# Two 256-column matmuls, one per request, in place of each 512-column matmul of the four down projections

## The chip, the core and the metric

The kernel runs on one core of one Trainium2 chip. The metric is the device time of one execution in microseconds (us), of which lower is better. TensorE (PE) does the matmuls, and every matmul has a weight load of its own, which the profile lists as a separate engine row, PEld. VectorE (DVE) and ScalarE (ACT) prepare operands and empty the accumulators, GpSimd (POOL) does a little elementwise work, and SyncE (SP) issues the loads of weights from memory.

## What is computed

A two-layer encoder trunk is applied to two requests of 256 tokens and 1024 channels each, with shared weights. Cut to what matters here:

```python
def swiglu(x, wg, wu, wd):
    return (jax.nn.silu(x @ wg) * (x @ wu)) @ wd

for layer in range(2):
    x = x + 0.5 * swiglu(rmsnorm(x, g[layer, 0]), wg[layer, 0], wu[layer, 0], wd[layer, 0])
    x = x + mixer(rmsnorm(x, g[layer, 1]))      # layer 0: pooling and Hyena; layer 1: attention
    x = x + 0.5 * swiglu(rmsnorm(x, g[layer, 2]), wg[layer, 1], wu[layer, 1], wd[layer, 1])
```

The inner width of a SwiGLU is 2816. There are four SwiGLUs, and so four down projections `... @ wd`, each from 2816 to 1024 channels.

## The kernel before

**Layout.** Channels lie on the 128 partitions and tokens along the free dimension. The 512 columns of every activation are the 256 tokens of the first request followed by the 256 of the second. A projection therefore multiplies a 128 x 128 block of weights by 128 x 512 activations and adds into one PSUM bank of 512 float32 columns.

**Three products per block.** Both operands are kept as a high and a low part of type float32r (`wh`, `wl` for weights, `hh`, `hl` for the activations of a down projection, `xh`, `xl` for those of the up projections and the others). The helper `three` (lines 831 to 836) issues, for one block k, weight-high by activation-high (line 832), weight-high by activation-low (line 835) and weight-low by activation-high (line 836). Lines 832 and 835 name the same weight block, and each has a load of its own in the trace.

**Units.** A "unit" (function `unit`, lines 852 to 879) is one pass over the blocks of one weight tile. In a down projection the 22 blocks of an output chunk of 128 channels are done in two units of 11, which add into one bank; a unit is thus 33 matmuls, a down projection 16 units, and the four of them 64. The two banks 0 and 1 take turns between output chunks (`unit_bank`). Between the first and second matmul of the last block of a chunk, `three` makes PE wait (`between`) until DVE has emptied the bank that the next chunk will use.

**Order around a unit.** SP loads the raw weights of a unit (line 255). When the unit two places earlier is finished, ACT copies them to `wh` (`split_high`, line 288), DVE subtracts to get `wl` (`split_low`, line 295), and PE waits for that at the start of the unit (line 863). After a chunk's second unit DVE adds half the bank to the residual `x` (line 655), ACT scales and squares it (lines 335, 337) and DVE makes the low part and adds the squares (lines 584, 592). The stages are called up0, down0, w_in, w_out, up1, down1, up2, down2, qkv, w_o, up3 and down3; down0 also carries three small matmuls of the Hyena filter (line 906), and down3 transposes the result for the output (line 922).

**Other matmuls named below.** Attention scores (lines 937 to 939) are float32r matmuls of 64 rows and 256 columns, two heads at a time on the two halves of the rows, each with its own weight load. Sums of squares per head (line 970) are float32 matmuls of 2 columns. The inverse transform of the Hyena mixer (line 1138) is float32 with 256 columns; a float32 matmul stands in the trace as two records, each with a load, and runs its columns twice per record.

Of the kernel before, what the change touches and what calls it, by code (L numbers as in the profile page):

```python
# [29 lines left out]
SEQ = 256  # L30
NSEQ = 2
# [67 lines left out]
def build_trunk(nc, a, y_prompt, y_sample):  # L99
# [17 lines left out]
    with ExitStack() as ctx:  # L117
        def sb(name, shape, dt=F32, where=ctx):
            return where.enter_context(nc.sbuf_tensor(name, shape, dt))
# [8 lines left out]
        wh = [sb(f"wh{s}", [P, KF // 2, P], F32R) for s in range(2)]  # L128
        wl = [sb(f"wl{s}", [P, KF // 2, P], F32R) for s in range(2)]
# [17 lines left out]
        def region(rows):  # L147
            own = ExitStack()
            got = [sb(*r, where=own) for r in rows]
            own.close()  # L150
            return got

        hh, hl = region([("hh", [P, KF, TOK], F32R), ("hl", [P, KF, TOK], F32R)])
# [30 lines left out]
        wh, wl = wh + [wh2], wl + [wl2]  # L184
# [59 lines left out]
        @block.sync  # L244
        def _(sp):
            for n in range(4):
                half = slice(n // 2 * (D // 2), (n // 2 + 1) * (D // 2))
                sp.dma_start(xrow[:, n % 2 * 2:n % 2 * 2 + 2, half],
                             (a["x_sample"] if n % 2 else a["x_prompt"])[0].rearrange("(t p) c -> p t c", p=P)[:, :, half])\
                  .then_inc(x_in[n], 16)  # L250

            def load(ph, i):
                for j in range(ph.per):
                    sp.wait_ge(low, ph.unit(i, j) - 2 + LOW_CREDIT)
                    sp.dma_start(raw[j][:, 0:ph.kt, :], unit_source(ph, i, j)).then_inc(raw_in[j], 16)

            for ph in phases:
                if ph.name == "w_in":
                    for i in range(ph.iters):
                        load(ph, i)  # L260
                else:
                    with sp.Fori(0, ph.iters) as i:
                        load(ph, i)
# [565 lines left out]
        @block.tensor  # L829
        def _(pe):  # L830
            def three(out, w, k, b, hi, lo, at, start, stop, between=None):
                pe.matmul(out, wh[w][:, k, :], hi[:, at, :], start=start, stop=False)  # L832
                if between:
                    pe.wait_ge(*between)
                pe.matmul(out, wh[w][:, k, :], lo[:, at, :], start=False, stop=False)  # L835
                return pe.matmul(out, wl[w][:, k, :], hi[:, at, :], start=False, stop=stop)  # L836
# [15 lines left out]
            def unit(ph, i, j, waits=None, hooks={}, ks=None):  # L852

                w = split_place(ph, i, j)[0]
                half = ph.name.startswith("down")
                first = not half or j % 2 == 0
                ends = j in ph.groups_at
                hi, lo = ((hh, hl) if half else (ah, al) if ph.name == "w_out" else (oh, ol) if ph.name == "w_o"
                          else (xh, xl))
                b = unit_bank(ph, i, j)  # L860
                ks = ks or range(ph.kt)
                if ks[0] == 0:
                    pe.wait_ge(low, ph.unit(i, j) + 1 + LOW_CREDIT)
                if ks[0] == 0 and first and (ph.name == "qkv" or isinstance(i, int) and i == 0 and j == 0):
                    pe.wait_ge(*bank_read(ph, i, j))

                after = None
                if ph.name != "qkv" and ends:
                    after = bank_read(ph, i + (j + 1) // ph.per, (j + 1) % ph.per)
                for k in ks:  # L870
                    if k in hooks:
                        hooks[k]()
                    if waits and waits[k]:
                        pe.wait_ge(*waits[k])
                    last = three(bank[b][:, :], w, k, b, hi, lo, k + (KF // 2 if half and j % 2 else 0),
                                 start=first and k == 0, stop=ends and k == ph.kt - 1,
                                 between=after if k == ph.kt - 1 else None)
                if ks[-1] == ph.kt - 1:
                    last.then_inc(unit_done, 1)
# [10 lines left out]
            for d in range(KD):  # L890
# [5 lines left out]
                for t in range(TT):  # L896
                    last = pe.transpose(bank[d][:, t * P:(t + 1) * P], xrow[:, t, d * P:(d + 1) * P], ident)
# [142 lines left out]
            for ph in phases:  # L1040
# [61 lines left out]
                if name == "w_in":  # L1102

                    pe.wait_ge(filt_done, 8)
                    for n in range(4):
# [3 lines left out]
                        for t in range(2):  # L1109
                            last = pe.matmul(bank[4 + n][:, :], dft[:, cs, t, m * P:(m + 1) * P],  # L1110
                                             (hdif if cs else hsum)[:, t, :], start=(t == 0), stop=(t == 1))
                        last.then_inc(kf_mm, 1)

                    for n in range(4):
                        s, m = n // 2, n % 2
# [4 lines left out]
                        for cs in range(2):  # L1120
                            for t in range(2):
                                last = pe.matmul(bank[4 + 2 * (n % 2) + cs][:, :], dft[:, cs, t, m * P:(m + 1) * P],  # L1122
                                                 ut[:, 2 * s + t, :], start=(t == 0), stop=(t == 1))
# [9 lines left out]
                    for c in range(KH):  # L1133
                        for s in range(NSEQ):
                            if c == 0:
                                pe.wait_ge(spec_done, 4 * (s + 1))
                            for k in range(4):
                                last = pe.matmul(bank[4 + c][:, s * SEQ:(s + 1) * SEQ],  # L1138
                                                 spec[:, s, k // 2, k % 2, c * P:(c + 1) * P], idft[:, k, :],
                                                 start=(k == 0), stop=(k == 3))  # L1140
# [125 lines left out]
```

## Time and profile before

| quantity | value |
|---|---|
| median of the 2 runs shown | 1911.08 us (1910.95 to 1911.2) |
| span of the profiled execution, first to last instruction | 1909.3 us |
| what lies around the span, median less span | 1.8 us |
| PE busy | 1887.2 us, 99% of the span, 8579 matmul records |
| PEld busy | 1537.3 us, 81% |
| DVE, ACT, POOL busy | 921.8, 647.1, 79.7 us |
| mean granted TensorE clock | 0.998 of 2.4 GHz |

No separate time of the profiled execution is listed, so its span is set beside the median of the runs; the two differ by 1.8 us. Matmuls are pipelined and the end of each is modelled: a record of 0.39 us overlaps the next one, which starts 0.227 us after it. What a matmul costs is therefore read from start to start, or from the length of a stretch divided by the matmuls in it, and not from the mean duration.

### The profile page before, as it was taken

The page shows a single profiled execution, that of the slowest core. Times are in us where ns is not written, and L with a number is a line of the kernel's source. Part 1 is how long each engine was busy: PE and PEld are TensorE (multiplying, and loading weights), DVE is VectorE, ACT ScalarE, POOL GpSimd, SP SyncE. Part 2 cuts the span into 40 slices and gives each one's busy share as a digit, 9 for nine tenths or more (in the row PEclk, how much of TensorE's full clock was granted, in tenths as well). Part 3 has the DMA queues.
Part 4 walks back from the last instruction along what each step waited for, and adds up shares of the span by engine and source line. Part 5 has one row for each costly group of instructions (what it writes and reads, how often), then busy time and mean ns, then how long its engine had stood idle before and what let it go on. Part 6 is the DMA issues. An engine that isn't in the chain of part 4 may idle for free.

```text
span 1909.3 us, 23383 instructions
## 1 busy us (share of the span) xinstructions
PE 1887.2 (99%) x8579; PEld 1537.3 (81%) x8579; DVE 921.8 (48%) x1166; ACT 647.1 (34%) x859; POOL 79.7 (4%) x63
## 2 busy tenths in 40 slices
PE   6999999999999999999999999999999999999999
PEld 5888888878688888888888888888777788888887
DVE  6444444366555444433544443336776654444321
ACT  4333332233243333322333232225656533333221
POOL 2000000012300000000000000001111000000000
PEclk9999999999999999999999999999999999999999
DMA  6333333243033333333233334323222133333331
GB/s 174 92 98 99 99 105 101 81 133 92 30 91 97 99 97 91 113 97 97 78 99 99 97 91 120 91 83 94 64 82 83 55 100 93 94 99 103 112 107 52
DMA packets 349165, 180.34 MB, mean 94 GB/s; under 512 B 12922, under 2 KB 347525, under 8 KB 349126
## 3 DMA queue, kind: packets, MB, share of 16 engines
q1 hardware_dynamic: 333504, 169.89, 30.6%
q10 hardware_dynamic: 15622, 9.93, 2.0%
q8 instruction: 24, 0.39, 0.1%
q14 instruction: 15, 0.12, 0.0%
HBM read 177.70 MB, written 3.93 MB: 95 GB/s over the span
## 4 chain that ended last, share of the span: by engine, by line
PE 98%; DVE 1%; DMA 0%; ACT 0%; issue 0%; ACTq 0%
PE bank L832 31%; PE bank L836 30%; PE bank L835 30%; PE bank L957 1%; PE bank L1138 1%; PE bank L1122 1%; PE bank L970 1%; PE bank L948 1%; DVE xl L584 0%; DMA vrow<-in_v_params 0%; PE bank L978 0%; PE bank L1110 0%; PE bank L937 0%; PE bank L885 0%; PE bank L1088 0%; PE bank L922 0%
## 5 line engine op out<-in xcount | busy, mean ns | idle before, releaser
L295 DVE TENSOR_TENSOR wl<-raw,wh 128x1024 fp32r<-128x1024 f32 (+1 forms) x296 | 393.4, 1329 | 685.5 <-ACT wh L288 684.1
L832 PE MATMUL bank<-xh,wh 128*128 128x512 f32 x1728 | 682.6, 395 | 6.7 <-DVE xl L584 6.7
L835 PE MATMUL bank<-xl,wh 128*128 128x512 f32 x1728 | 674.0, 390 | 0.0
L836 PE MATMUL bank<-xh,wl 128*128 128x512 f32 x1728 | 673.5, 390 | 0.0
L288 ACT ACTIVATE wh<-raw 128x1024 fp32r<-128x1024 f32 (+1 forms) x296 | 333.7, 1127 | 515.4 <-PE bank L836 515.0
L832 PEld LDWEIGHTS bank<-xh,wh 128*128 128x128 f32 x1728 | 324.8, 188 | 85.9 <-issue 12.9
L836 PEld LDWEIGHTS bank<-xh,wl 128*128 128x128 f32 x1728 | 325.0, 188 | 68.6
L835 PEld LDWEIGHTS bank<-xl,wh 128*128 128x128 f32 x1728 | 325.1, 188 | 66.4 <-issue 1.4
L832 PE MATMUL bank<-hh,wh 128*128 128x512 f32 x704 | 274.9, 391 | 0.0
L836 PE MATMUL bank<-hh,wl 128*128 128x512 f32 x704 | 274.0, 389 | 0.0
L835 PE MATMUL bank<-hl,wh 128*128 128x512 f32 x704 | 273.9, 389 | 0.0
L832 PEld LDWEIGHTS bank<-hh,wh 128*128 128x128 f32 x704 | 132.2, 188 | 28.1 <-issue 1.2
L836 PEld LDWEIGHTS bank<-hh,wl 128*128 128x128 f32 x704 | 132.2, 188 | 27.6
L835 PEld LDWEIGHTS bank<-hl,wh 128*128 128x128 f32 x704 | 132.2, 188 | 27.3
L353 ACT ACTIVATE hh<-ua 128x512 f32 (+1 forms) x88 | 55.6, 632 | 247.3 <-DVE ua L620 247.3
L349 ACT ACTIVATE ga<-ga 128x512 f32<-128x512 f32 x88 | 55.7, 632 | 165.9 <-DVE ga L610 165.9
L622 DVE TENSOR_TENSOR hl<-ua,hh 128x512 f32 (+1 forms) x88 | 61.0, 693 | 79.2 <-ACT hh L353 79.2
L335 ACT ACTIVATE xh<-x,vec 128x512 fp32r<-128x512 f32 (+1 forms) x48 | 34.7, 723 | 132.4 <-DVE x L655 125.2
L610 DVE TENSOR_TENSOR ga<-bank,rbc 128x512 f32<-128x512 f32 x100 | 68.4, 684 | 8.9 <-PE bank L836 8.8
L610 DVE TENSOR_TENSOR ua<-bank,rbc 128x512 f32<-128x512 f32 x88 | 60.2, 684 | 12.1 <-PE bank L836 12.1
L620 DVE TENSOR_TENSOR ua<-ga,ua 128x512 f32<-128x512 f32 x88 | 60.9, 692 | 5.8 <-DVE ua L610 0.5
L584 DVE SCALAR_TENSOR_TENSOR xl<-x,vec,xh 128x512 fp32r<-128x512 f32 (+1 forms) x48 | 40.6, 856 | 37.1 <-ACT xh L335 37.1
(144 smaller groups left out, 1023.4 us busy)
## 6 DMA issues: line engine op xcount, KB each, us to landing
raw<-in_ffn_w_gate SPq DMA_DIRECT2D x88, 512.0 KB, 3.8
raw<-in_ffn_w_up SPq DMA_DIRECT2D x88, 512.0 KB, 3.9
raw<-in_ffn_w_down SPq DMA_DIRECT2D x64, 704.0 KB, 4.5
raw<-in_w_qkv SPq DMA_DIRECT2D x24, 512.0 KB, 3.8
raw<-in_w_in_ab SPq DMA_DIRECT2D x16, 512.0 KB, 3.9
raw<-in_w_out_ab SPq DMA_DIRECT2D x8, 512.0 KB, 3.6
raw<-in_w_o SPq DMA_DIRECT2D x8, 512.0 KB, 3.6
braw<-bias_by_column ACTq DMA_DIRECT2D x16, 192.0 KB, 3.8
```

The source lines that it names most:

```text
L288: act.activation(wh[w][:, 0:ph.kt, :], raw[r][:, 0:ph.kt, :], ACT.Copy).then_inc(high, 1)
L295: dve.tensor_tensor(wl[w][:, 0:ph.kt, :], raw[r][:, 0:ph.kt, :], wh[w][:, 0:ph.kt, :].bitcast(F32), ALU.subtract).then_inc(low, 1)
L335: act.activation(xh[:, bass.ds(d, 1), :], x[:, bass.ds(d, 1), :], ACT.Copy, scale=col(V_NORM + norm * KD + d)).then_inc(xh_done, 1)
L349: act.activation(g[:, :], g[:, :], ACT.Silu).then_inc(silu_done, 1)
L353: act.activation(hh[:, bass.ds(f, 1), :], u[:, :], ACT.Copy).then_inc(hh_done, 1)
L584: dve.scalar_tensor_tensor(out=xl[:, bass.ds(d, 1), :], in0=x[:, bass.ds(d, 1), :], scalar=col(V_NORM + norm * KD + d), in1=xh[:, bass.ds( ...
L610: dve.tensor_tensor(out, src, r, ALU.mult).then_inc(evac, 1)
L620: dve.tensor_tensor(u[:, :], g[:, :], u[:, :], ALU.mult).then_inc(h_done, 1)
L622: dve.tensor_tensor(hl[:, bass.ds(f, 1), :], u[:, :], hh[:, bass.ds(f, 1), :].bitcast(F32), ALU.subtract).then_inc(hl_done, 1)
L832: pe.matmul(out, wh[w][:, k, :], hi[:, at, :], start=start, stop=False)
L835: pe.matmul(out, wh[w][:, k, :], lo[:, at, :], start=False, stop=False)
L836: return pe.matmul(out, wl[w][:, k, :], hi[:, at, :], start=False, stop=stop)
```

## The change

`three` gets a second form for the down projections, which are the calls with `hi` equal to `hh`. It goes over the two requests, and for each issues the three products on that request's 256 columns. All other projections keep the 512-column form.

```diff
             def three(out, w, k, b, hi, lo, at, start, stop, between=None):
+                if hi is hh:
+                    for s in range(NSEQ):
+                        cols = slice(s * SEQ, (s + 1) * SEQ)
+                        pe.matmul(out[:, cols], wh[w][:, k, :], hi[:, at, cols], start=start and s == 0, stop=False,
+                                  skip_group_check=True)
+                        if between and s == 0:
+                            pe.wait_ge(*between)
+                        pe.matmul(out[:, cols], wh[w][:, k, :], lo[:, at, cols], start=False, stop=False,
+                                  skip_group_check=True)
+                        last = pe.matmul(out[:, cols], wl[w][:, k, :], hi[:, at, cols], start=False, stop=stop,
+                                         skip_group_check=True)
+                    return last
                 pe.matmul(out, wh[w][:, k, :], hi[:, at, :], start=start, stop=False)
                 if between:
                     pe.wait_ge(*between)
```

## Rows read from the trace of the kernel before

**Rows 1.** The page, busy time by engine, and the chain that ended last.
```profile
PE 1887.2 (99%) x8579; PEld 1537.3 (81%) x8579; DVE 921.8 (48%) x1166; ACT 647.1 (34%) x859; POOL 79.7 (4%) x63
...
PE 98%; DVE 1%; DMA 0%; ACT 0%; issue 0%; ACTq 0%
```

**Rows 2.** The four down stages: us, then each engine's busy time (records), clock, DMA.
```profile
265.24:387.36 122.12, 122.12 (x536) 99.46 (x535) 49.13 (x61) 32.05 (x34) 0.00 (x0) 1.00 0.32 94
803.18:922.86 119.68, 119.68 (x529) 99.13 (x528) 41.47 (x40) 30.91 (x31) 0.00 (x0) 1.00 0.33 96
1163.13:1282.81 119.68, 119.68 (x530) 99.13 (x528) 41.46 (x40) 30.91 (x31) 0.00 (x0) 1.00 0.33 96
1781.14:1904.21 123.07, 123.07 (x557) 101.67 (x555) 30.67 (x25) 25.43 (x23) 0.00 (x0) 1.00 0.32 91
```

**Rows 3.** Costliest groups on the page: a down projection's matmuls and loads.
```profile
L832 PE MATMUL bank<-hh,wh 128*128 128x512 f32 x704 | 274.9, 391 | 0.0
...
L832 PEld LDWEIGHTS bank<-hh,wh 128*128 128x128 f32 x704 | 132.2, 188 | 28.1 <-issue 1.2
L836 PEld LDWEIGHTS bank<-hh,wl 128*128 128x128 f32 x704 | 132.2, 188 | 27.6
L835 PEld LDWEIGHTS bank<-hl,wh 128*128 128x128 f32 x704 | 132.2, 188 | 27.3
```

**Rows 4.** Timeline inside down1: start us, length us, engine, line, operation.
```profile
810.21 0.39 PE L835 MATMUL bank<-hl,wh 128*128 128x512 f32 x1
810.21 0.19 PEld L836 LDWEIGHTS bank<-hh,wl 128*128 128x128 f32 x1
810.43 0.39 PE L836 MATMUL bank<-hh,wl 128*128 128x512 f32 x1
810.44 0.19 PEld L832 LDWEIGHTS bank<-hh,wh 128*128 128x128 f32 x1
810.66 0.39 PE L832 MATMUL bank<-hh,wh 128*128 128x512 f32 x1
```

**Rows 5.** Timeline of ACT and DVE in down1, around the end of a chunk.
```profile
818.34 1.38 ACT L288 ACTIVATE wh<-raw 128x1408 fp32r<-128x1408 f32 x1 [6.10 <-PE bank L836]
...
819.75 1.63 DVE L295 TENSOR_TENSOR wl<-raw,wh 128x1408 fp32r<-128x1408 f32 x1 [5.85 <-ACT wh L288]
821.30 0.69 DVE L655 SCALAR_TENSOR_TENSOR x<-bank,x 128x512 f32 x1
```

**Rows 6.** Timeline of PE, float32: 64 records of 2 x 256 columns.
```profile
505.56 13.98 PE L1138 MATMUL bank<-idft,spec 128*128 128x256 f32 x64
```

**Rows 7.** Timeline of PEld and PE: loads for matmuls of 2 columns.
```profile
1375.34 0.97 PEld L970 LDWEIGHTS bank<-cst,sqk 128*128 128x128 f32 x8
...
1375.37 1.03 PE L970 MATMUL bank<-cst,sqk 128*128 128x2 f32 x8
```

**Rows 8.** Timeline of PE: attention scores, then 512-column matmuls.
```profile
1387.68 0.39 PE L937 MATMUL bank<-kh,qh 64*128 64x256 f32 x2
1387.90 0.29 PE L938 MATMUL bank<-kl,qh 64*128 64x256 f32 x2
1388.02 0.29 PE L939 MATMUL bank<-kh,ql 64*128 64x256 f32 x2
1388.14 0.28 PE L937 MATMUL bank<-kh,qh 64*128 64x256 f32 x2
1388.25 0.29 PE L938 MATMUL bank<-kl,qh 64*128 64x256 f32 x2
1388.37 0.28 PE L939 MATMUL bank<-kh,ql 64*128 64x256 f32 x2
1388.59 0.50 PE L832 MATMUL bank<-xh,wh 128*128 128x512 f32 x1
1388.93 0.40 PE L835 MATMUL bank<-xl,wh 128*128 128x512 f32 x1
...
1390.10 0.39 PE L832 MATMUL bank<-xh,wh 128*128 128x512 f32 x1
```

**Rows 9.** Timeline of PEld in the same scores.
```profile
1387.90 0.19 PEld L939 LDWEIGHTS bank<-kh,ql 64*128 64x128 f32 x2
1388.02 0.20 PEld L937 LDWEIGHTS bank<-kh,qh 64*128 64x128 f32 x2
```

## The prediction

> **What bounds the kernel now.** The page's busy times come first: PE is busy for 99% of the span, and the chain that ended last is PE for 98% [rows 1]. Nothing waits for memory or for another engine except at the start, so what changes is what PE itself needs. The next view is the busy time in the stretches of the four down stages [rows 2]. Down1 and down2 hold 528 matmuls of the projection each and take 119.68 us: 0.2267 us per matmul, with PE busy all the time, at a clock of 1.00, which is the level of 2.4 GHz. Down0 and down3 are longer by the filter matmuls and the transposes and have the same 528. Then the groups of instructions [rows 3]: 704 matmuls for each of the three lines, 2112 in all, each with a load of its own, also where lines 832 and 835 load the same block twice running. Loads are not merged now, so the reader may count on a load for every matmul after the change as well. Last the timeline [rows 4]: a matmul starts 0.22 to 0.23 us after the one before, and the load for the next matmul starts within 0.01 us of the start of the current one. The load lies wholly beside the running matmul. At 2.4 GHz 512 columns take 0.2133 us, so 0.0133 us of each 0.2267 is something besides columns.
>
> **The change part by part.** It removes 2112 matmuls of 512 columns and adds 4224 of 256, with 2112 more loads. Columns, operands and results stay as they were, and no instruction of another engine is added. Removed: 2112 x 0.2267 = 478.7 us of PE's time. Added: 4224 times P, the time from one 256-column matmul with its load to the next. The change is worth 2112 x (2P - 0.2267). No down projection of the trace has 256 columns, so P is bounded from both sides.
>
> - Half of today's matmul: if the 0.0133 us grows with the columns, P = 0.1133 us and the change costs nothing.
> - The load alone: matmuls of two columns hide nothing and leave the engine to the loads. Eight loads of 128 columns take 0.97 us by the first start and the last end, and one record 0.19, so they follow each other every (0.97 - 0.19) / 7 = 0.111 us [rows 7]. This is the floor: P = 0.111, a gain of 2112 x (0.2267 - 0.222) = 10 us. The columns alone would let it go lower: 64 records of 512 streamed columns take 13.98 us, (13.98 - 0.38) / 63 = 0.216 each, 0.108 per 256 columns [rows 6].
> - The nearest row: the scores are float32r matmuls of 256 columns, each with a 128-column load on its own rows. Pairs of heads run side by side, and from the second to the last pair four steps take 1388.37 - 1387.90 = 0.47 us, 0.1175 us a step [rows 8]. In them a load starts with the running matmul as well and is over before the next one [rows 9]. P = 0.1175 costs 2112 x (0.2350 - 0.2267) = 17.5 us.
> - The whole 0.0133 us per matmul whatever its columns: P = 0.1067 + 0.0133 = 0.120 us, which costs 2112 x 0.0133 = 28 us.
>
> I take 0.1175, because that row has the same type, the same columns and a load per matmul. It differs in having 64 rows and two matmuls side by side. One more row points the same way: after the scores, five 512-column matmuls follow each other every (1390.10 - 1388.93) / 5 = 0.234 us, twice 0.117, and not every 0.2267 [rows 8]. Where PE has just run short matmuls, float32r is a little slower than in a long even stream, and a stage of short matmuls may stay in that state.
>
> What the trace lets us weigh against a page: the load's row is 0.111 us and the stream's 0.108 per 256 columns [rows 6, 7], so one all but fills the other. The Trainium skill, in "TensorE: Matmul & The Clock Gate", section Back-to-back issue gap, has a warm matmul follow the last after its columns at 2.4 GHz plus about 2.5 ns, and in section LDWEIGHTS a load take its columns at 1.2 GHz. By these, 512 columns would take 215.8 ns, 256 columns 109.2 ns and a load 106.7 ns, and the split would cost 2112 x 2.6 ns, some 5 us (an estimate from that page). The trace disagrees with the first of these figures, at 226.7 ns for 512 float32r columns.
>
> Beside PE: a unit's weights are split early enough. In down1 a unit ends at 818.14 (two units of 7.48 us after 803.18), ACT's copy starts at 818.34, DVE's subtraction ends at 821.38 [rows 5], and the unit that needs them starts at 825.62. That is 4.2 us of cover, and it grows with a longer unit (66 x 0.1175 = 7.76 us against 7.48). The wait `between` is now passed with five 256-column matmuls left instead of two of 512, 0.13 us earlier; DVE's read of a bank ends at 821.99 [rows 5], and the bank's next use is 11 us later. Behind that wait only PE's own matmuls queue. Both cost nothing. The loads from memory are issued on the same events and have the same cover. Nothing is late next, for no stall goes away.
>
> The profiled execution spans 1909.3 us, and 17.5 us more makes 1926.8; the median of the runs lies 1.8 us above the span, so the forecast for a run is 1928.6 us.
>
> **The rivals.** *Free split*: the 0.0133 us goes with the columns, P = 0.1133, time 1911. For it: the 0.0133 us could be the reading of 4-byte columns at full rate, since float32, which passes over its columns twice, takes 0.216 us for 512 streamed columns [rows 6]. Against it: the scores at 0.1175 [rows 8].
>
> *A fixed cost per matmul*: P = 0.120, time 1911.1 + 28 = 1939. For it: if the weight swap costs the 0.0133 us, each half pays it. Against it: the scores do better than 0.120.
>
> *The load no longer fits beneath the matmul* (the slower side): a matmul of 256 columns offers 0.107 us of cover, and a load's record lasts 0.188 us [rows 3]. If the next matmul had to wait for the end of that record, counted from the start of the running matmul, P would be 0.19 and the stage would take 4224 x 0.19 = 803 us, 324 more: time 2235. It decides as soon as the uncovered part is over 0.009 us per matmul: 2% is 38.2 us, over 4224 matmuls, from P = 0.1224 on. For it: PEld is busy 83% of the time in these stages already [rows 2], and the sum of the load records would become 4224 x 0.188 = 794 us in a stage of about 500. Against it: those records are longer than the load, for loads follow each other every 0.111 us [rows 7] and the scores run at 0.1175 with such records [rows 8, 9]. The Trainium skill, in "Perfetto Trace Analysis", section Identifying the Most-Contended Engine, judges TensorE's headroom by the busy share of its loads, and speaks for this rival. By that rule, the rows of 0.188 us against a spacing of 0.111 us make the share too high to be taken as it stands.
>
> *Issue*: PE has to be given twice the instructions in the same time, one every 0.057 us. In the scores twelve loads and twelve matmuls go by in 0.69 us, 0.029 us each [rows 8], but that is a short burst. A sustained limit of, say, 0.062 us per instruction (an estimate, put between the two) would make P = 0.124 and the time 1956.
>
> That the change doesn't do what it says would take loads that are shared between matmuls of one block; line 835 reloads line 832's block today [rows 3], so I give this no chance.
>
> **How the numbers follow.** P near 0.1175 (1920 to 1933): 0.42. Free split, 1907 to 1920: 0.25. Fixed cost, 1933 to 1948: 0.20. The load not covered, beyond 1949: 0.08. Issue, beyond 1949: 0.04. A true gain, down to the load's floor at 1901: 0.01. The range from 1907 to 1946 leaves out the last three and a little of the fixed cost, about 0.15. A measurement of this kernel can tell about 2% from no change, 1873 to 1949. Faster by over 2% would need P below 0.1043, less than the columns alone take at 2.4 GHz (0.1067): 0.01. Slower by over 2% is the sum of load and issue with a little of the fixed cost's end: 0.13. The rest, 0.86, is within 2%.
>
> **What would show it.** The three groups of lines with hh and hl should stand with 1408 matmuls and 1408 loads each. Down1 as a stretch should take 1056 x 0.1175 = 124.1 us instead of 119.7. In the timeline a load should start with each matmul and the next matmul follow 0.117 us after it. A stretch of 119.7 us speaks for the free split, 126.7 for the fixed cost, over 129 for load or issue; between these two, a load that starts late after the running matmul means issue, and one that starts with it and holds up the next means the load. ACT and DVE should do the same work, and PE should not wait for either. If DVE's split were to end a PE wait in a down stage, the cover worked out above would be wrong.

## The result, and the profile after

The changed kernel takes 1939.28 us at the median (1938.5 to 1940.07), against 1911.08 before: 1.0147 times the time, 95% interval 1.0128 to 1.0166. It is 28.2 us slower, which by the 2% bound counts as no change. The span of the profiled execution went from 1909.3 to 1938.3 us.

First the page of the changed kernel: the busy times, the chain that ended last, and the groups of a down projection. They answer to [rows 1] and [rows 3]; line 832 of before is now line 835 for the down projections.

```profile
PE 1915.6 (99%) x10691; PEld 1648.6 (85%) x10691; DVE 921.7 (48%) x1166; ACT 647.0 (33%) x859; POOL 79.8 (4%) x63
...
PE 98%; DVE 1%; DMA 0%; ACT 0%; issue 0%; ACTq 0%
...
L835 PE MATMUL bank<-hh,wh 128*128 128x256 f32 x1408 | 399.3, 284 | 0.0
L841 PE MATMUL bank<-hh,wl 128*128 128x256 f32 x1408 | 398.4, 283 | 0.0
L839 PE MATMUL bank<-hl,wh 128*128 128x256 f32 x1408 | 398.4, 283 | 0.0
...
L839 PEld LDWEIGHTS bank<-hl,wh 128*128 128x128 f32 x1408 | 270.3, 192 | 0.2
L835 PEld LDWEIGHTS bank<-hh,wh 128*128 128x128 f32 x1408 | 270.3, 192 | 1.3 <-issue 1.2
L841 PEld LDWEIGHTS bank<-hh,wl 128*128 128x128 f32 x1408 | 270.2, 192 | 0.0
```

PE is still 98% of the chain, and DVE, ACT and POOL have the busy times of before. Each of the three groups has twice the matmuls and twice the loads. A load's record grew from 188 to 192 ns, which is the length that each of the eight loads of [rows 7] has, where loads follow each other without a gap.

Next the four down stages, as [rows 2]: us, then the busy time of each engine with its records. Each window runs from the first matmul's start to one spacing after the last.

```profile
265.09:394.08 128.99, 128.99 (x1063) 127.43 (x1062) 49.13 (x61) 32.03 (x34) 0.00 (x0) 1.00 0.31 89
809.95:936.66 126.71, 126.71 (x1057) 126.71 (x1056) 41.47 (x40) 30.88 (x31) 0.00 (x0) 1.00 0.31 91
1176.96:1303.67 126.71, 126.71 (x1058) 126.71 (x1056) 41.47 (x40) 30.88 (x31) 0.00 (x0) 1.00 0.31 91
1803.47:1933.20 129.73, 129.73 (x1085) 129.68 (x1083) 30.67 (x25) 25.41 (x23) 0.00 (x0) 1.00 0.30 87
```

Down1 and down2 took 119.68 us each and now take 126.71: 126.71 / 1056 = 0.1200 us per matmul. The four stages together grew from 484.55 to 512.14 us, by 27.6, of the 29.0 us by which the span grew. The other 1.4 us lie between down2 and down3, a stretch that took 498.33 us before and 499.80 here; in the run below that only changes the order of the products it took 498.25, so nothing ties them to the change. The loads fill the stage: PEld is busy for all of 126.71 us, where it was busy for 99.13 of 119.68. The clock column is 1.00 as before.

Last the timeline at the start of down0, where the 512-column matmuls of up0 end, and two matmuls inside down1 that lie 60 apart.

```profile
264.86 0.39 PE L848 MATMUL bank<-xh,wl 128*128 128x512 f32 x1
...
265.09 0.28 PE L835 MATMUL bank<-hh,wh 128*128 128x256 f32 x1
265.09 0.19 PEld L839 LDWEIGHTS bank<-hl,wh 128*128 128x128 f32 x1
265.20 0.28 PE L839 MATMUL bank<-hl,wh 128*128 128x256 f32 x1
...
265.32 0.28 PE L841 MATMUL bank<-hh,wl 128*128 128x256 f32 x1
...
265.44 0.28 PE L835 MATMUL bank<-hh,wh 128*128 128x256 f32 x1
...
857.82 0.28 PE L835 MATMUL bank<-hh,wh 128*128 128x256 f32 x1
...
865.02 0.28 PE L835 MATMUL bank<-hh,wh 128*128 128x256 f32 x1
```

The first spacing is 0.11 us, the next ones 0.12, and inside down1 it is (865.02 - 857.82) / 60 = 0.1200. A load still starts with the running matmul, as in [rows 4].

### The profile page after: what moved, and what is told of

The parts are those of the page before. It is cut to its first block, busy times and chain, and to the rows that moved or that the text cites. A ratio compares the mean times of both kernels' runs of the same rounds, so it can differ in the third digit from the quotient of the medians.

```text
span 1938.3 us, 27607 instructions
## 1 busy us (share of the span) xinstructions
PE 1915.6 (99%) x10691; PEld 1648.6 (85%) x10691; DVE 921.7 (48%) x1166; ACT 647.0 (33%) x859; POOL 79.8 (4%) x63
## 4 chain that ended last, share of the span: by engine, by line
PE 98%; DVE 1%; DMA 0%; ACT 0%; issue 0%; ACTq 0%
PE bank L844 22%; PE bank L847 22%; PE bank L848 22%; PE bank L835 9%; PE bank L841 9%; PE bank L839 9%; PE bank L969 1%; PE bank L1150 1%; PE bank L1134 1%; PE bank L982 1%; PE bank L960 1%; DVE xl L584 0%; DMA vrow<-in_v_params 0%; PE bank L990 0%; PE bank L1122 0%; PE bank L949 0%
## 5 line engine op out<-in xcount | busy, mean ns | idle before, releaser
L835 PE MATMUL bank<-hh,wh 128*128 128x256 f32 x1408 | 399.3, 284 | 0.0
L841 PE MATMUL bank<-hh,wl 128*128 128x256 f32 x1408 | 398.4, 283 | 0.0
L839 PE MATMUL bank<-hl,wh 128*128 128x256 f32 x1408 | 398.4, 283 | 0.0
L835 PEld LDWEIGHTS bank<-hh,wh 128*128 128x128 f32 x1408 | 270.3, 192 | 1.3 <-issue 1.2
L839 PEld LDWEIGHTS bank<-hl,wh 128*128 128x128 f32 x1408 | 270.3, 192 | 0.2
L841 PEld LDWEIGHTS bank<-hh,wl 128*128 128x128 f32 x1408 | 270.2, 192 | 0.0
```

The costliest lines, as they stand in the source:

```text
L835: pe.matmul(out[:, cols], wh[w][:, k, :], hi[:, at, cols], start=start and s == 0, stop=False, skip_group_check=True)
L839: pe.matmul(out[:, cols], wh[w][:, k, :], lo[:, at, cols], start=False, stop=False, skip_group_check=True)
L841: last = pe.matmul(out[:, cols], wl[w][:, k, :], hi[:, at, cols], start=False, stop=stop, skip_group_check=True)
```

## The experiments

Of the bounds that the prediction gave for P, the result is the last: 0.0133 us on top of the columns, in every matmul. The experiments ask whether this 0.0133 us is a fixed price of a float32r matmul ("fixed"), a load that needs 0.120 us ("load"), or reading the load beside the columns ("contention"). In what follows, a spacing is the time from the start of one matmul to the start of the next inside an even stretch. Each run is a single execution, except the last two with four each; all spacings are read where the granted clock is 1.00.

**Unequal pieces.**

```diff
-                    for s in range(NSEQ):
-                        cols = slice(s * SEQ, (s + 1) * SEQ)
+                    first = {"down0": 448, "down1": 384, "down2": 320, "down3": 288}[name]
+                    for s, cols in enumerate((slice(0, first), slice(first, TOK))):
```

> The same work as in the changed kernel, but each 512 columns are cut in unequal pieces: 448+64 in down0, 384+128 in down1, 320+192 in down2, 288+224 in down3. Theory 'fixed': a float32r matmul takes its columns at 2.4 GHz and 0.0133 us on top. Then the spacing from the start of a long piece to the next matmul is 0.2000, 0.1733, 0.1467 and 0.1333 us for 448, 384, 320 and 288 columns. Theory 'load': a matmul takes 0.2267/512 us per column (0.1984, 0.1700, 0.1417, 0.1275 us for the same pieces), and 0.120 us is the least time between two loads, so that 256 columns are held up by it. The short pieces are bound by their loads under both: 0.111 us (the floor of the load rows before) under 'fixed', 0.120 us under 'load'.

The time was 2016.29 us beside 1911.27 for the kernel before on the same chip. The four stages:

```profile
264.98:433.42 168.44, 168.44 (x1063) 158.75 (x1061) 49.13 (x61) 32.17 (x34) 0.00 (x0) 1.00 0.24 68
849.45:1001.23 151.78, 151.78 (x1057) 151.78 (x1055) 41.47 (x40) 30.93 (x31) 0.00 (x0) 1.00 0.26 76
1241.72:1377.69 135.97, 135.97 (x1057) 135.97 (x1055) 41.46 (x40) 30.92 (x31) 0.00 (x0) 1.00 0.29 85
1877.74:2009.29 131.55, 131.55 (x1084) 131.54 (x1083) 30.67 (x25) 25.44 (x23) 0.00 (x0) 1.00 0.29 86
```

The timeline in down2, the short pieces of one block and the start of the next:

```profile
1242.15 0.25 PE L835 MATMUL bank<-hh,wh 128*128 128x192 f32 x1
...
1242.24 0.28 PE L839 MATMUL bank<-hl,wh 128*128 128x192 f32 x1
...
1242.35 0.27 PE L841 MATMUL bank<-hh,wl 128*128 128x192 f32 x1
...
1242.47 0.33 PE L835 MATMUL bank<-hh,wh 128*128 128x320 f32 x1
```

A stage has 176 blocks of three long and three short pieces. Less what down0 and down3 had besides before (2.44 and 3.39 us over 119.68 in [rows 2]), a block takes 0.943, 0.862, 0.773 and 0.728 us. "Fixed" gives 3 x (columns + 0.0133) + 3 x 0.111 = 0.933, 0.853, 0.773 and 0.733; "load" gives 0.955, 0.870, 0.785 and 0.743. "Load" is 0.008 to 0.015 too high everywhere; "fixed" meets 320+192 and is 0.005 to 0.010 off in the others. A least time of 0.120 us between two loads is wrong: short pieces follow each other faster. The time is spread unevenly inside a block, so only its sum is compared: in down2 the three long pieces take 0.169, 0.145 and 0.146 us on average and the short ones 0.088, 0.113 and 0.113. Unequal pieces are worse than equal ones; the sums fit, within 0.010 us, short pieces that cost a load's 0.111 us each, however few their columns.

**Narrower loads, 512 columns.**

```diff
+                    rows, outs = {"down0": (64, 128), "down1": (128, 64), "down2": (128, 32), "down3": (128, 128)}[name]
...
+                        o, r, m = out[0:outs, cols], slice(0, rows), slice(0, outs)
+                        pe.matmul(o, wh[w][r, k, m], hi[r, at, cols], start=start and s == 0, stop=False,
+                                  skip_group_check=True)
...
```

Here `cols` is all 512. The new lines are for the down projections alone, and the other projections keep the old ones; `three` is also given the stage's name, as in the other runs that differ by stage. With fewer channels loaded, a matmul also writes fewer rows of the bank.

> The kernel before with 512 columns, but down0 uses only 64 of the 128 rows of each block, down1 loads only 64 of the 128 output channels, down2 only 32, and down3 is unchanged (the rest of the work in these stages is left out). Theory 'fixed': 0.2267 us per matmul in all four. Theory 'contention' (reading a weight load beside a full-rate float32r stream delays the stream, 0.0133 us for 128 load columns): 0.2267 in down3, 0.2200 in down1, 0.2167 in down2, and 0.2267 in down0, where the load has 128 columns. Theory 'load': 0.2267 in all, since the columns set the time.

The time was 1915.81 us beside 1911.27. Down1 (64 channels) and down2 (32):

```profile
803.40:924.84 121.44, 121.44 (x529) 70.89 (x528) 41.45 (x40) 30.90 (x31) 0.00 (x0) 1.00 0.33 95
1165.10:1287.42 122.32, 122.32 (x529) 57.58 (x528) 41.46 (x40) 30.89 (x31) 0.00 (x0) 1.00 0.32 94
```

Per matmul that is 121.44 / 528 = 0.2300 and 122.32 / 528 = 0.2317 us, a little slower than with full loads; with 64 rows (down0) and in the unchanged down3 it was 0.2267 inside a unit. "Contention" expected 0.2200 and 0.2167 and falls in this form. None of the three expected that narrower loads cost 0.003 to 0.005 us more.

**Narrower loads, 256 columns.** The same edit, with each product split in two requests.

> The changed kernel with 256 columns, with the same cuts: 64 rows in down0, loads of 64 channels in down1, of 32 in down2, down3 as in the changed kernel (the rest of these stages is left out). Theory 'fixed': 0.120 us per matmul in all four stages. Theory 'load': a load of 64 or 32 columns takes half or a quarter of the time and no longer binds, so down1 and down2 fall to 0.1133, and down0 and down3 stay at 0.120. Theory 'contention': 0.1133 in down1, 0.110 in down2, 0.120 in down3 and down0.

The time was 1930.86 us. Down1 (64 channels) and down2 (32):

```profile
810.09:929.77 119.68, 119.68 (x1057) 119.68 (x1056) 41.46 (x40) 30.93 (x31) 0.00 (x0) 1.00 0.33 96
1170.07:1294.44 124.37, 124.37 (x1057) 113.94 (x1056) 41.45 (x40) 30.96 (x31) 0.00 (x0) 1.00 0.32 93
```

With loads of 64 channels, 1056 matmuls of 256 columns take 119.68 us, to the hundredth what 528 of 512 columns with full loads took before: 0.1133 us each, as "load" and "contention" both expected. So "fixed" falls as a price of any float32r matmul, and the width of the load matters, or that of the output, which narrows with it. Beside the unsplit stages with the same narrow loads, the split gains 1.8 us with 64 channels (121.44 to 119.68) and costs 2.05 with 32 (122.32 to 124.37). With 32 channels a matmul took 0.1178, which no theory expected, and with 64 rows and loads of 128 channels (down0) 0.1200.

**Order of the products.**

```diff
+                    for n, (a_, b_) in enumerate(((wh, hi), (wh, lo), (wl, hi))):
+                        for s in range(NSEQ):
...
```

> The changed kernel with the six matmuls of a block in another order: both requests for the first product, then both for the second, then for the third, so that matmuls that follow each other write to different halves of the bank and load the same weight block twice running. 'Fixed', 'load' and 'contention' all expect 0.120 us per matmul and the time of the changed kernel, 1939 us. If the extra 0.0133 us came from adding into columns that the matmul before has just written, or if a repeated load were skipped, the spacing would fall towards 0.107 to 0.113 us and the time to 1885 to 1911 us.

The time was 1938.54 us, and down1 again 126.71 us:

```profile
809.95:936.66 126.71, 126.71 (x1057) 126.70 (x1056) 41.46 (x40) 30.90 (x31) 0.00 (x0) 1.00 0.31 91
```

Neither the half of the bank that a matmul adds into nor a repeated weight block changes anything, and no load is skipped (1056 in the stage).

**One size per stage, long.**

```diff
+                    cols = slice(0, {"down0": 448, "down1": 384, "down2": 320, "down3": 288}[name])
+                    pe.matmul(out[:, cols], wh[w][:, k, :], hi[:, at, cols], start=start, stop=False)
...
```

> The kernel before, with one matmul per product as there, but only over the first 448 columns in down0, 384 in down1, 320 in down2 and 288 in down3 (the other columns are left out). Theory 'fixed': 0.2000, 0.1733, 0.1467 and 0.1333 us from start to start. Theory 'two limits': the stream takes 0.2267/512 us per column (0.1984, 0.1700, 0.1417, 0.1275) and only where the load of the next block is no longer covered does it add to that; so 448, 384 and 320 come out at the second set, and 288 at 0.1275 or a little above, up to 0.133, if the load already shows there.

The time was 1787.53 us, with columns left out. Inside one unit of down0, down1 and down2, two matmuls each that lie 30 apart:

```profile
308.32 0.37 PE L834 MATMUL bank<-hh,wh 128*128 128x448 f32 x1
...
314.40 0.37 PE L834 MATMUL bank<-hh,wh 128*128 128x448 f32 x1
...
825.40 0.33 PE L834 MATMUL bank<-hh,wh 128*128 128x384 f32 x1
...
830.60 0.33 PE L834 MATMUL bank<-hh,wh 128*128 128x384 f32 x1
...
1152.54 0.31 PE L834 MATMUL bank<-hh,wh 128*128 128x320 f32 x1
...
1156.94 0.31 PE L834 MATMUL bank<-hh,wh 128*128 128x320 f32 x1
```

The spacings are 0.2027, 0.1733 and 0.1467 us; 288 columns gave 0.1317 inside a unit. With full loads, 320 and 384 columns stand exactly where "fixed" puts them, with 256 (0.1200) and 512 (0.2267); 448 is 0.003 above and 288 0.0016 below. "Two limits" (0.1984, 0.1700, 0.1417) falls at 448, 384 and 320; at 288 its bounds, 0.1275 to 0.133, hold the 0.1317.

**One size per stage, short.** The same edit with 192, 224, 240 and 256.

> The same with 192 columns in down0, 224 in down1, 240 in down2 and 256 in down3 (the other columns are left out; units become so short that PE may wait between units, which is not counted: the spacing inside a unit is read). Theory 'fixed': 0.111, 0.111, 0.1133 and 0.120 us, the load's floor and then columns plus 0.0133. Theory 'two limits', with a load slowed by a full stream beside it: 0.120 in all four, or rising to 0.120 as the stream fills the interval; 256 columns alone must give 0.120 as in the changed kernel, or the second request's columns matter.

The time was 1709.71 us, with columns left out. Two matmuls 30 apart in down1 and in down2:

```profile
782.60 0.27 PE L834 MATMUL bank<-hh,wh 128*128 128x224 f32 x1
...
785.95 0.27 PE L834 MATMUL bank<-hh,wh 128*128 128x224 f32 x1
...
1088.37 0.27 PE L834 MATMUL bank<-hh,wh 128*128 128x240 f32 x1
...
1091.73 0.27 PE L834 MATMUL bank<-hh,wh 128*128 128x240 f32 x1
```

0.1117 and 0.1120 us, and 192 columns gave 0.1117 in the even units: the load's floor of [rows 7], 0.111, holds for float32r as well, to 0.001. At 240 columns "fixed" expected 0.1133. 256 columns of one request alone gave 0.120 inside a unit, so the second request plays no part. From 240 to 256 columns the spacing rises by 0.008 us where the columns add 0.0067.

**Widths between.** The changed kernel with `m = slice(0, {"down0": 96, "down1": 112, "down2": 120, "down3": 64}[name])` for output channels.

> The changed kernel with 256 columns, but loads of only 96, 112, 120 and 64 of the 128 output channels in down0, down1, down2 and down3 (the other channels are left out). Theory 'fixed': 0.120 us everywhere, which the 0.113 for 64 channels in an earlier run already speaks against. Theory 'two limits': the load's time goes with its width, so 96 channels (0.75 x 0.120 = 0.090) and 112 (0.105) are covered and give the stream's 0.1133, 120 (0.1125) sits at the edge with 0.1133 to 0.117, and 64 gives 0.1133.

The time was 1924.68 us, with channels left out. Down1 (112) and down2 (120):

```profile
806.49:930.85 124.36, 124.36 (x1057) 124.36 (x1056) 41.46 (x40) 30.91 (x31) 0.00 (x0) 1.00 0.32 93
1171.14:1295.06 123.92, 123.92 (x1058) 123.91 (x1057) 41.45 (x40) 30.90 (x31) 0.00 (x0) 1.00 0.32 93
```

0.1178 and 0.1173 us; 96 channels gave 0.1160 and 64 again 0.1133 inside a unit. Between 64 and 128 channels the spacing at 256 columns rises with the width only roughly (120 channels are a little faster than 112) and without the edge that "two limits" had.

**The split everywhere.** The condition `if hi is hh:` becomes `if True:`.

> The split of the change made in every projection, not only in the four down projections: 7296 float32r matmuls of 512 columns become 14592 of 256. If 0.120 us per matmul of 256 columns holds wherever it runs, the time is 1911 + 7296 x 0.0133 = 2008 us, PE still waits for nothing, and all stages show 0.120 us. If the cost belongs to the down projections alone (their accumulation over two units, their unit length), the up stages come out elsewhere: at 0.1133 us per matmul the time stays near 1939 us.

The time was 2008.19 us beside 1910.93 for the kernel before, where 2008 was expected. The largest group, of the projections that read `xh`, the up projections above all:

```profile
L835 PE MATMUL bank<-xh,wh 128*128 128x256 f32 x3456 | 986.6, 285 | 7.3 <-DVE xl L584 7.2
```

The price does not belong to the down projections: of the 10367 spacings between matmuls that read `xh` or `xl`, 9919 are 0.120 us, and up1 took 14.1 us longer, as 1056 x 0.0133 has it. That the total met 2008 is in part luck. The 7296 leave out the matmuls that read `ah` and `oh`, which were split as well: 7680 x 0.0133 = 102 us, and 97.3 were measured. About half of the gap lies in the attention stage, where 576 matmuls cost 5.2 us more instead of 7.7.

**Narrower loads at 320 and 384 columns.** As in the long sizes, with (64, 320), (64, 384), (96, 320) and (96, 384) channels and columns.

> One matmul per product as in the kernel before, with narrower loads at column counts that ran evenly with full loads (0.1467 us for 320, 0.1734 for 384): 64 output channels with 320 columns in down0, 64 with 384 in down1, 96 with 320 in down2, 96 with 384 in down3 (the other columns and channels are left out). Theory 'fixed per matmul': 0.1467, 0.1733, 0.1467, 0.1733 us. Theory 'contention' (columns at 2.4 GHz plus 0.0133 us for every 128 columns of load read beside the stream): 0.1400, 0.1667, 0.1433, 0.1700.

The time was 1778.19 us, with columns and channels left out. Down1 (64 channels, 384 columns):

```profile
766.43:857.95 91.52, 91.52 (x529) 71.13 (x528) 41.45 (x40) 30.90 (x31) 0.00 (x0) 1.00 0.43 125
```

91.52 / 528 = 0.1733 us, as with full loads ("contention": 0.1667). 64 channels with 320 columns gave 0.1445 inside a unit, 96 channels with 320 columns 0.1467, and 96 with 384 spacings between 0.1733 and 0.175. So a narrower load helps where it was in the way, at 256 columns, and hardly or not at all at 320 and more. "Contention" falls for good, and "fixed" describes full loads only.

**Bfloat16 read from float32r storage.**

```diff
+                    half = lambda v: v.bitcast(mybir.dt.bfloat16)[:, 1::2]
+                    pieces = {"down0": 1, "down1": 1, "down2": 2, "down3": 2}[name]
...
+                        pe.matmul(out[:, cols], half(wh[w][:, k, :]), half(hi[:, at, cols]), start=start and s == 0,
+                                  stop=False, skip_group_check=True)
```

> The down projections with the upper 16 bits of the same operands read as bfloat16 (the lower bits are left out of the products): 512 columns per matmul in down0 and down1, two of 256 in down2 and down3. If the 0.0133 us is the price of changing weights, whatever the type, the spacing stays at 0.2267 and 0.120 us. If it comes from float32r, whose columns and loads are read with four bytes at full rate, it shrinks to the 0.0025 us that float32 rows show (0.216 for 512 streamed columns): 0.216 and 0.109 us, and the split then costs under 0.003 us per pair.

The time was 1909.51 us beside 1912.56. Down1 with 512 columns and down2 with two of 256, then the load of one group:

```profile
802.10:921.55 119.45, 118.72 (x517) 50.69 (x527) 41.40 (x40) 30.82 (x31) 0.00 (x0) 1.00 0.33 96
1161.84:1281.53 119.69, 119.69 (x1058) 102.46 (x1057) 41.44 (x40) 30.84 (x31) 0.00 (x0) 1.00 0.33 96
...
L841 PEld LDWEIGHTS bank<-hl,wh 128*128 128x128 bf16 x1056 | 102.0, 97 | 56.5
```

Some matmul records of down1 are missing, the stage's first among them; so the window starts at the second of the 528, and 119.45 / 527 = 0.2267 us. Down2 has 119.69 / 1056 = 0.1133 us. The load's record shrinks from 188 to 97 ns, and the split costs nothing. Yet 512 columns are no faster in down1: read with a stride of four bytes, they keep their 0.2267 (0.225 in down0). Each expectation was met by half: the 0.0133 us at 512 columns is not the type's, and what the split adds is gone where loads are shorter. The columns beside them are bfloat16 as well, so the run does not show which of the two it takes.

**Bfloat16 storage, unsplit and split.** The tiles `wh`, `wl`, `xh`, `xl`, `hh`, `hl`, `ah`, `al`, `oh`, `ol` are declared with the other type, here and for the rest:

```diff
-        hh, hl = region([("hh", [P, KF, TOK], F32R), ("hl", [P, KF, TOK], F32R)])
+        hh, hl = region([("hh", [P, KF, TOK], BF), ("hl", [P, KF, TOK], BF)])
```

> The kernel before, unsplit, with the high and low parts of all projections stored as bfloat16 instead of float32r (the parts then hold fewer bits; scores and the mixer stay as they were). The 16 bits lie side by side, where the earlier bfloat16 run read every second one and still took 0.226 us per 512 columns. If the extra 0.0133 us of a 512-column matmul comes from columns four bytes apart, it goes and the spacing is 0.216 us: 7296 x (0.2267 - 0.216) = 78 us less, about 1833 us. If it belongs to the matmul whatever is read, the spacing stays at 0.2267 us and the time at 1911 us.

The time was 1828.28 us, 0.9561 of before (0.9545 to 0.9577). The timeline inside down1, two matmuls 12 apart, and the stage:

```profile
805.82 0.38 PE L833 MATMUL bank<-hh,wh 128*128 128x512 bf16 x1
...
808.41 0.38 PE L833 MATMUL bank<-hh,wh 128*128 128x512 bf16 x1
...
770.20:884.16 113.96, 113.48 (x520) 51.67 (x528) 41.45 (x40) 30.81 (x31) 0.00 (x0) 1.00 0.35 101
```

113.96 / 528 = 0.2158 us. The extra time over the columns (0.2133) falls from 0.0133 to 0.0025 us, and 7680 x 0.0109 = 84 us, where 83 were measured (the 7296 of the expectation leave out the matmuls that read `ah` and `oh`). This version is faster than both kernels; its high and low parts hold fewer bits than float32r, so it isn't a replacement without a look at the accuracy that is wanted.

> The same bfloat16 storage with the split of the change in the four down projections. If a load that is short enough makes the split free, as the run with strided bfloat16 suggests, a 256-column matmul takes half of what a 512-column one takes in the run beside it, and the two runs agree within 6 us (twice 0.109 against 0.216: 0.002 us in each of 2112 pairs is 4 us). If every matmul pays 0.0133 us as in float32r, the split costs 28 us again.

The time was 1832.8 us, 0.9585 of before (0.9569 to 0.9601), 4.5 us over the unsplit run beside it. Down1:

```profile
771.34:886.62 115.28, 115.28 (x1057) 103.33 (x1057) 41.45 (x40) 30.81 (x31) 0.00 (x0) 1.00 0.34 100
```

115.28 / 1056 = 0.1092 us: the split adds 2 x 0.1092 - 0.2158 = 0.0026 us to each pair, 5 us over the four stages. The Trainium skill, in "TensorE: Matmul & The Clock Gate", section Back-to-back issue gap, gives the columns at 2.4 GHz and some 2.5 ns more as the isolated gap from one matmul to the next. For bfloat16 side by side the trace agrees, at 0.2158 and 0.1092 us; for float32r it does not, at 0.2267 and 0.1200.

## Why the prediction was right, and where it was off

- **What bounds the kernel.** Right: PE is the chain for 98% before and after, and nothing else moved. That nothing waits "except at the start" is not quite so: outside the down stages PE waits 8.7 us for DVE and ACT before and 9.4 after, in other projections and in attention. ACT's and DVE's work in down1 is the same to 0.1 us, and PE waits for neither there, so the cover of 4.2 us and the earlier `between` cost nothing, as worked out.
- **What is removed and added.** Right: 1408 matmuls and 1408 loads in each of the three groups, none merged.
- **P.** This is the term that was mis-sized. The prediction wrote "I take 0.1175", from the scores of [rows 8], and it measured 0.1200: 4224 x 0.0025 = 10.6 us, which is the whole gap between the forecast of 1928.6 and 1939.28. The bound "the whole 0.0133 us per matmul whatever its columns" gave 28 us and was met to 0.2 us. The range from 1907 to 1946 held the result because it was drawn over that rival too: the part that the prediction bet on, 1920 to 1933 at 0.42, missed. The 0.1175 itself was read rightly: the 16 bursts of scores give 0.116 to 0.119. The scores differ in having 64 rows, two matmuls at once and only six steps in a burst; the run with 64 rows and one matmul at a time had 0.1200, so the rows alone aren't it. The pairing and the short burst are what is left, and neither was tried by itself.
- **The second pointer to 0.1175**, that 512-column matmuls after the scores follow every 0.234 us and that a stage of short matmuls may stay in that state, did not carry over: from the second spacing of down0 on the stage ran at an even 0.1200.
- **The rivals.** *A fixed cost per matmul* had the right number, at a chance of 0.20. Its reason, "if the weight swap costs the 0.0133 us, each half pays it", is not what the runs show: matmuls of 256 columns with loads of 64 channels, or with bfloat16 loads, take 0.1133. A *free split* is what happens with strided bfloat16 (0.2267 a pair against 0.2267), and not with full float32r loads. *The load no longer fits beneath the matmul* had a wrong price, 0.19 us, taken from the record's length. One reading beside it is wrong: in [rows 9] a load starts at 1387.90 and ends at 1388.09, and the next matmul starts at 1388.02 [rows 8], so its record is not over before the next one. That the cost at 256 columns falls with a narrower or a bfloat16 load is shown: full float32r loads cost 0.1200 - 0.1133 = 0.0067 us per matmul more than loads of 64 channels or of strided bfloat16, and 4224 times that are the 28 us. *Issue* does not bind: at 256 bfloat16 columns PE got a matmul and a load every 0.1092 us for a whole stage.

What stays open is why a full float32r load costs 0.0067 us beside 256 columns while the same total stands as columns plus 0.0133 us at 256, 320, 384 and 512 columns. No single form that was tried (a fixed price, a limit on loads, a delay in proportion to the load) fits every run: 512 columns with loads of 64 or 32 channels came out at 0.2300 and 0.2317, slower than with 128, and 32 channels at 256 columns at 0.1178. That it was the load's bytes or its duration wasn't separated either, since bfloat16 loads are shorter in both; nor was a load's width from the output's, which narrows with it, or a load's type from that of the columns beside it.

## What to carry to other kernels

Where PE is the chain, take the spacing from start to start in an even stretch and subtract the columns at the granted clock: what is left, times the matmuls added, was the right price for halving full float32r matmuls here, better than a nearby row from a short burst of paired matmuls with fewer rows. Keep a piece at or above the load's own spacing (0.111 us here, some 240 columns), because anything shorter costs as much as that; and look at how the operands are stored before cutting matmuls, since 16-bit parts side by side took 0.0109 us off every 512-column matmul.

## What the runs showed that was not expected

- A 512-column matmul costs 0.2267 us (0.225 in down0) when bfloat16 is read with a stride of four bytes and 0.2158 when the elements lie side by side. So the distance between elements, not the type, goes with the difference; the loads' elements and the columns' moved together, so whose distance it is stays open.
- Narrower loads made 512-column matmuls slower: 0.2300 us with 64 channels and 0.2317 with 32, against 0.2267 with 128. With 64 channels, two matmuls of 256 columns are faster than one of 512 (119.68 against 121.44 us for the stage).
- PEld busy for 100% of a stage meant a stage only 5.9% longer (126.71 against 119.68 us) than with PEld at 83%.
